# Up- and down-projection of a conv FFN: other distances for Silu and product, another start of the down tiles, another ScalarE order

## The edit

Silu of a g item is issued two items after it on ScalarE and its product three items after it on POOL, counted in items of either part, instead of when more than two g items are listed. Down tile 0 is begun with chunks 0 to 8 as soon as the product of chunk 8, first token half, is there; the last two chunks follow after the wait for chunk 10. Tile 1 is computed whole behind it. Before, tiles 0 and 1 were both begun with ten chunks after the wait for chunk 9. In ScalarE's order behind the second half of the first layer (DN_ACT) each cast and each eviction stands one tile earlier.

```diff
-DN_ACT = 'r0 s0 r1 s1 r2 s2 c0 r3 s3 e0 c1 r4 s4 e1 c2 r5 s5 e2 c3 r6 s6 e3 c4'
+DN_ACT = 'r0 s0 r1 s1 c0 r2 s2 e0 c1 r3 s3 e1 c2 r4 s4 e2 c3 r5 s5 e3 c4 r6 s6'
...
-                w.wait_ge(*pool.after('h', gi, l, hf * 11 + 9, nh - 1))
-                ps = [take(dve.after('x2', gi, l, hf, t), 'dn', gi, l, hf, t, banks=2) for t in range(min(nt, 2))]
-                for t in range(min(nt, 2)):
-                    down(ps[t], hf, t, range(10))
                 for t in range(nt):
+                    p = take(dve.after('x2', gi, l, hf, t), 'dn', gi, l, hf, t, banks=2)
+                    if t == 0:
+                        w.wait_ge(*pool.after('h', gi, l, hf * 11 + 8, 0))
+                        down(p, hf, t, range(9))
                     w.wait_ge(*pool.after('h', gi, l, hf * 11 + 10, min(t // 4, nh - 1)))
-                    if t < 2:
-                        r = down(ps[t], hf, t, [10])
-                    else:
-                        p = take(dve.after('x2', gi, l, hf, t), 'dn', gi, l, hf, t, banks=2)
-                        r = down(p, hf, t, range(11))
+                    r = down(p, hf, t, range(9, 11) if t == 0 else range(11))
                     r.then_inc(*pe.inc('dn', gi, l, hf, t))
...
             def up(j, which, h):          # ScalarE
+                n_up[0] += 1
...
                 if which == 'g':
-                    pend.append((j, h))
-                    while len(pend) > 2:
-                        finish()
+                    pend.append((j, h, n_up[0]))
+                while pend and pend[0][2] <= n_up[0] - 2:
+                    finish()              # Silu
...
                 def product(j, which, h):  # POOL
+                    n_up[0] += 1
+                    while pend and pend[0][2] <= n_up[0] - 3:
+                        finish()          # a * g
...
                     if which == 'g':
-                        pend.append((j, h))
-                        while len(pend) > 2:
-                            finish()
+                        pend.append((j, h, n_up[0]))
```

More of the change, by code:

```diff
@@ L920, in finish @@
             def finish():
-                j, h = pend.pop(0)
+                j, h, _ = pend.pop(0)
                 h0, cols = grp.halves[h]
@@ L932, in ffn @@
             nxt = self.after_layer(grp, l)
+            n_up = [0]
             def up(j, which, h):
+                n_up[0] += 1
                 h0, cols = grp.halves[h]
```

## What the kernel has to compute

```python
x = LayerNorm(ALPHA * x + mix)              # mixer, then norm 2l+1
up = x @ w_up                               # 1024 -> 5632
c = causal_dwconv(up, conv_w, past) + conv_b
a, g = split(c, 2)                          # 2 x 2816
f = (silu(g) * a) @ w_down                  # 2816 -> 1024
x = LayerNorm(ALPHA * x + f)                # norm 2l+2
```

## Where the time went without the edit

| | before |
|---|---|
| median of 3 runs | 5192.1 us (5182.58 to 5192.15) |
| profiled execution, its own time | 5179.97 us |
| span of the profile (slowest core) | 5178.4 us |
| spans of the 8 cores | 5166.7 to 5178.4 us |
| granted TensorE clock, by core | 0.935 to 0.943 |
| TensorE matmul busy | 4442.7 us, 86% |
| VectorE busy | 2884.7 us, 56% |
| ScalarE busy | 2095.4 us, 40% |
| POOL busy | 1239.5 us, 24% |
| chain that ended last, by engine | PE 66%, DVE 13%, issue 8%, DMA 6%, ACT 5% |
| down-projection matmuls (L692) | 2904, 685.2 us busy, 116.9 us idle before them |

### One profiled run, no edit

The page is one execution under the profiler, slowest core; times in us unless marked ns, Lnnn a source line. Parts: engine busy times, 40 slices in busy tenths (PEclk is TensorE's granted clock), DMA queues, the critical chain, the costliest instruction groups (busy, mean ns, idle before and its releaser), DMA issues.

```text
span 5178.4 us, 75484 instructions; the slowest of 8 cores (5166.7 to 5178.4 us)
## 1 busy us (share of the span) xinstructions
PE 4442.7 (86%) x23986; PEld 2172.2 (42%) x23986; DVE 2884.7 (56%) x4892; ACT 2095.4 (40%) x4144; POOL 1239.5 (24%) x2037
## 2 busy tenths in 40 slices
PE   4877989689899989999898989998999889895555
PEld 2333434344444434444344444444444444443444
DVE  0637545457647546656656645765565564753434
ACT  2316443255426443445325542644244532642323
POOL 0014311144004310244004300332023300432111
PEclk8988989899999999999999999999999999997868
DMA  8596736776222111323231111323131013113655
GB/s 166 95 177 115 137 70 116 157 131 135 82 94 101 64 34 64 106 86 93 76 106 70 64 46 70 108 74 114 69 108 70 31 58 106 67 66 134 230 159 184
DMA packets 212346, 522.15 MB, mean 101 GB/s; under 512 B 23174, under 2 KB 135662, under 8 KB 183734
## 3 DMA queue, kind: packets, MB, share of 16 engines
q0 software_dynamic: 159344, 365.20, 27.7%
q1 hardware_dynamic: 52614, 152.13, 9.0%
HBM read 505.54 MB, written 95.62 MB: 116 GB/s over the span
## 4 chain that ended last, share of the span: by engine, by line
PE 66%; DVE 13%; issue 8%; DMA 6%; ACT 5%; POOL 1%; SPq 1%; DVEq 0%; ACTq 0%; POOLq 0%
PE pb L444 25%; PE pb L433 24%; PE pb L692 11%; PE pb L453 3%; DVE lnst L1050 3%; DMA ar<-w_down 1%; DVE x_tok L1258 1%; ACT L812 1%; PE pb L665 1%; ACT tb L872 1%; PE pb L425 1%; DVE tb L1201 1%; ACT tb L783 1%; DMA wr<-wscr 1%; DVE tf L1134 1%
## 5 line engine op out<-in xcount | busy, mean ns | idle before, releaser
L433 PE MATMUL pb<-xT,wr 128*128 128x512 bf16 (+1 forms) x7056 | 1431.9, 363 | 13.1 <-DVE tf L1284 5.2
L444 PE MATMUL pb<-xT,wr 128*128 128x512 bf16 (+1 forms) x5760 | 1223.3, 367 | 41.1 <-DVE tf L1134 22.1
L433 PEld LDWEIGHTS pb<-xT,wr 128*128 128x128 bf16 x7056 | 662.3, 99 | 738.7 <-issue 25.4
L444 PEld LDWEIGHTS pb<-xT,wr 128*128 128x128 bf16 x5760 | 543.6, 100 | 641.0 <-issue 72.5
L692 PE MATMUL pb<-ar 128*128 128x512 bf16 x2904 | 685.2, 399 | 116.9 <-POOL ar L1434 112.7
L911 ACT ACTIVATE tb<-pb,prm 128x512 bf16<-128x512 f32 (+1 forms) x432 | 260.9, 650 | 747.9 <-PE pb L444 746.4
L1361 POOL DMA_DIRECT2D wr<-wscr x264 | 146.2, 554 | 1682.1 <-PE pb L444 914.1
L946 ACT ACTIVATE tf<-pb,prm 128x512 f32<-128x512 f32 (+1 forms) x540 | 406.4, 762 | 274.2 <-PE pb L433 145.4
L692 PEld LDWEIGHTS pb<-ar 128*128 128x128 bf16 x2904 | 293.4, 102 | 488.9 <-issue 188.2
L1402 POOL TENSOR_TENSOR x_tok<-x_tok,lnbc 128x1024 f32<-128x1024 f32 x132 | 310.1, 2358 | 664.4 <-DVE lnst L1060 549.1
L1275 DVE SCALAR_TENSOR_TENSOR tf<-pb,prm,tf 128x511 f32<-128x511 f32 x480 | 357.5, 745 | 168.5 <-ACT upc L955 135.2
(11 more groups left out here) (140 smaller groups left out, 4481.5 us busy)
## 6 DMA issues: line engine op xcount, KB each, us to landing
wr<-wscr POOLq DMA_DIRECT2D x144, 1024.0 KB, 5.6
wr<-wscr POOLq DMA_DIRECT2D x96, 768.0 KB, 4.5
wscr<-wr SPq DMA_DIRECT2D x36, 1024.0 KB, 5.5
ar<-wdscr POOLq DMA_DIRECT2D x16, 1536.0 KB, 10.5
wr<-w_up POOLq DMA_DIRECT2D x40, 512.0 KB, 10.1
ar<-wdscr POOLq DMA_DIRECT2D x16, 1280.0 KB, 13.1
wscr<-wr SPq DMA_DIRECT2D x24, 768.0 KB, 7.6
x_tok<-xp SPq DMA_DIRECT2D x32, 512.0 KB, 5.1
```

The costliest lines, as they stand in the source:

```text
L433: r = e.matmul(p[:, 0:cols], lhsT=wv[:, kc, c0:c0 + 128], rhs=xT[:, kc, h0:h0 + cols], start=(kc == 0), stop=(kc == 7))
L444: r = e.matmul(ps[h][:, 0:cols], lhsT=wv[:, kc, c0:c0 + 128], rhs=src(kc, h0, cols), start=(kc == 0), stop=(kc == nk - 1))
```

## Timing with the edit

Faster: a run takes 2.5% less time than it did.

The changed kernel is faster: its time is 0.9748 of the time before, 95% interval 0.9722 to 0.9773. From 5192.1 us that is 5061 us, 131 us less. Three executions of 5053.8 to 5065.3 us stand behind the changed kernel's side of the ratio; three more of 5307 to 5639 us, in which the cores of a die were granted a lower clock than in these, are left out, as such executions of the kernel before are.

The account below looks back on a forecast made before the run. TensorE was taken to bound the kernel; 50 us of boundary holes, 12 of slow start and 33 at the casts sum to 95 us, from 5192 to 5097 us, range 5060 to 5142.

Parts of the forecast that it names:

- the two main mechanisms: Less TensorE waiting at sixteen up- to down-projection boundaries, 50 + 12 us, and for casts at four first-layer ends, 33 us.
- The boundaries: Up- to down-projection of prompt groups: hole of 4.14 us shrinks to near 1 us, 50 us over sixteen, plus 12 us.
- slow start: TensorE behind each boundary hole, clock 0.84 over 11 us: the shorter hole saves some 0.8 us each, 12 us in all.
- The reason given for the boundaries: Nine chunks of down tile 0 need only older products; their 18 matmuls put 3.8 us of work into the gap.
- The places with casts: Four ends of the first layer's second half, before the layer norm: 9 us less waiting each, 36 us, less about 3.
- pushed into the last transposes: At the four places with casts, about 3 us of the 36 us saved was expected to return as waits there.
- Both reasons given: At the casts: tile 0 handed over at about 4068.5, not 4077.40; casts no longer behind the next but one tile's scaling.
- The way to the other side: Earlier Silu makes ScalarE wait, next taps late: 0.6 us in 22 columns of eight layer passes, 106 us; slower 0.03.

## Afterwards

### Why the prediction was right, and where a part was mis-sized

The forecast was 5097 us, 95 us less than before, with a range of 5060 to 5142 us. Measured is 0.9748 (0.9722 to 0.9773) of the time before, 5061 us: the direction and the two main mechanisms are right, and the time lies at the very edge of the range. The gain of 131 us was undersized by 36.

The main cause of the gain is that TensorE's idle time around the down-projections of the prompt groups went away, in two kinds: about 59 us at the sixteen boundaries from up- to down-projection, and about 59 us at the four places where layer norm, casts and transposes run between the down tiles. The sample group gave 9 us, and all else took 2 back; that is the 124.6 us between the two profiles.

**The boundaries: 3.1 us of hole and 0.8 us of slow start, times sixteen, 62 us.** Measured, from the last up matmul to the 88th down matmul, are 430.6 us before and 372.0 after, 58.6 us less. That this is near 62 is in part luck, as the "times sixteen" was wrong: the twelve boundaries of prompt groups 2 to 4 gave 61.2 us, 5.1 each, and the four of the first prompt group cost 2.6 us together. In the fourth group's first layer the boundary took 24.98 us before and 19.95 after; the hole gave 3.3 us of that (4.14 to 0.81) and the clock the rest. The stage that the forecast took its hole from had one of the shortest, 4.14 us; elsewhere in these groups a hole was up to 7.4 us long. The forecast also laid almost all of the 112.7 us of waiting for POOL's products to these sixteen boundaries; 23.3 us of it, in three waits, were the sample group's. In the first prompt group three of four boundaries gave nothing or cost 3 us. There POOL issues a load of weights between the last edge and the last products, and stands 6.5 us waiting to issue it; with tile 0 begun alone TensorE has only 18 matmuls to bridge that, and waited 13.4 us. With the load put behind the products that wait was 4.2 us and the kernel took 0.9648 (0.9543 to 0.9754) of the time before.

**The reason given for the boundaries: nine chunks of tile 0 need only older products.** True, but not needed. With the early start taken out and the early products kept, the hole of the fourth group's first layer was 1.0 us, and the down-projections of groups 2 to 4 took 492.9 us against 489.0 with the whole change. With the early products taken out and the start kept they took 504.4 us, with neither (the new order alone) 570.3 us. Each of the two fills most of the hole alone, 66 and 77 us; together they give 81 us, not 143. In group 1, the first prompt group, the early start does harm beside the early products: its four down-projections took 188.2 us without it and 199.4 with it.

**The places with casts: 9 of 11.0 us off each, 36 us, less 3 us pushed into the last transposes.** This is the mis-sized term: 33 us forecast, 59 measured (66.1 us less up to the last down matmul and 11.9 less behind it, without the 18.8 of the four boundaries). In the fourth group all 11.04 us of waits vanished, not nine. What followed a wait was not priced: 22 matmuls behind it took 7.04 and 6.09 us in the kernel before and 4.91 us after, so that this place gained 15.6 us outside its boundary (from 36.6 to 21.1 us), 4.5 of it without being a wait. And nothing was pushed into the last transposes: their waits were 0.04, 0.22 and 0.47 us before, 0.04, 0.32 and 0.47 after. Both reasons given are shown to work: with the old order of casts put back a place lost 10.1 us on average, and with the new order alone in the old kernel it gained 9.4 us. The rest, some 5 us a place, goes with tile 0 being handed over 9 us sooner: with tiles 0 and 1 begun together again the stretch from the 88th to the last down matmul took 17.2 us more over the four places, 4.3 each, and the first transpose waited 3.1 us.

The slow matmuls are the clock's. The stretches behind two such waits were granted 0.69 and 0.80 of the full 2.4 GHz, that is, part of their time at 1.2 GHz; without the waits they were granted 1.00. The Trainium skill, "TensorE: Matmul & The Clock Gate", section "HAM oscillation — how this bites in real kernels", tells of a kernel whose waits for data throttle TensorE again at every tile, so that the slow restart comes on top of the wait. The trace agrees, with those 7.04 and 6.09 us against 4.91, though not for every wait: see the last section.

**The sample group.** It was left out of the sum. Its down-projections waited 27.5 us for products and taps before and 16.6 us after; the stretch from the last prompt tile to the end became 9.1 us shorter. Between the cores of these two executions the same stretch differs by up to 8 us, but the means of the eight cores show the same gain, 474.4 us before and 465.1 after. The runs tell the parts of the change apart here: with the new order alone this mean was 472.3 us, with the early start added 455.8, with the early products added in its place 475.7, each read from one execution. By these the gain is the early start's, and the early products take part of it back.

**The way to the other side: Silu two items behind its column makes ScalarE wait and starves VectorE, 106 us.** One step of it is there: ScalarE's Silu waits for POOL's edges grew from 37.3 to 79.1 us. In groups 2 to 4 that did not reach TensorE: their second-half up matmuls take the same time before and after, to 0.1 us. TensorE waited longer in two other places. In the sample group TensorE's up matmuls waited 10.0 us for VectorE's taps instead of 5.2, and 5.7 us with the old distances put back. In group 1, in the second half of the second layer, they took 3.3 us longer, and 2.1 to 4.1 us longer on four of the eight cores, on none of them before; with the old distances put back four cores still lost about 3 us there, so what causes this stays open.

### What to carry to other kernels

When one engine waits for another at a stage boundary, there are two ways in: give it older work first, or make the last result earlier. Price them against the same hole, not as a sum: here 66 and 77 us made 81. Price a wait of TensorE with its restart behind it, and look at what the producing engine's queue has between its last input and the awaited output. One weight load in that place cost 38 us over sixteen stages, more than either way in gave once the other was there: over groups 2 to 4 the early start gave 4 us beside the early products, and they gave 15 beside it.

### What the hardware showed that was not expected

- Waits of equal length did not slow TensorE alike. In the old kernel with only the order of casts changed, the 8 transposes behind a wait of 3.15 us took 0.99 us and the next 22 matmuls 6.24. In the changed kernel with tiles 0 and 1 begun together again, they took 0.61 and 4.91 us behind a wait of 3.14 us, as at full clock. In the kernel before, the first wait of 2.53 us was followed by a tile at clock 0.80, the second by transposes at full speed. So a term per wait is a mean, not a rule: 4.5 us for three waits here.
- The issue of a weight load takes 0.59 us on POOL (0.87 to 0.94 us in the first group), and POOL's products stand behind it. The Trainium skill, "DMA: Bandwidth & Descriptors", section "SWDGE vs HWDGE vs iDMA", says that for DMAs issued from GpSimd one of its cores computes the descriptors in software; the trace agrees, as the issue is a span of its own on POOL and the product starts when it ends (4006.33 + 0.59 us, product at 4006.93, in the changed kernel with the old distances).
